# A hybrid encoder step on one core: x split once and kept in DRAM, GLU tiles in token order, row norms behind the products

**Profile.** One profiled execution on the slowest core, in us unless ns is written; L12 is line 12 of the kernel. 1 busy time (PEld: TensorE's weight loads), 2 busy tenths in 40 slices (PEclk: granted clock), 3 DMA queues, 4 the chain that ended last, 5 costly groups with the idle time before them and its releaser, 6 DMA issues.

```text
span 1270.0 us, 18373 instructions
## 1 busy us (share of the span) xinstructions
PE 1223.4 (96%) x6397; PEld 1021.7 (80%) x6397; DVE 958.5 (75%) x968; ACT 716.7 (56%) x882; POOL 406.9 (32%) x397
## 2 busy tenths in 40 slices
PE   6999988899999999889999999999999999999998
PEld 5887976778788888478888888888888888877886
DVE  5223866788794225879999999999999999986662
ACT  4213315656672122357778777877777777764221
POOL 1000006675142000034554445443554445530000
PEclk9999999999999999999999999999999999999999
DMA  7831001100244121489999999999999999975521
GB/s 261 170 63 28 14 18 59 34 24 5 79 153 173 67 69 47 149 292 381 375 378 382 381 375 364 377 378 380 385 397 386 406 401 397 397 292 200 166 92 58
DMA packets 79569, 287.45 MB, mean 226 GB/s; under 512 B 32865, under 2 KB 35617, under 8 KB 54175
## 3 DMA queue, kind: packets, MB, share of 16 engines
q1 hardware_dynamic: 69294, 268.93, 57.2%
q0 software_dynamic: 10224, 17.85, 3.7%
HBM read 275.60 MB, written 30.60 MB: 241 GB/s over the span
## 4 chain that ended last, share of the span: by engine, by line
PE 54%; DVE 3%; DMA 1%; issue 1%; ACT 0%; POOLq 0%; POOL 0%; SPq 0%; DVEq 0%; ACTq 0%
PE ps L463 17%; PE ps L465 17%; PE ps L464 17%; PE ps L1932 4%; PE ps L1939 1%; DVE whl L444 1%; DMA mem<-y_rows 0%; DMA mem<-h_rows,mem 0%; DVE mem L1768 0%; DVE mem L1871 0%; DVE mem L1870 0%; DMA y_rows<-mem 0%; PE ps L2294 0%; DVE mem L1760 0%; DVE ahl L444 0%
## 5 line engine op out<-in xcount | busy, mean ns | idle before, releaser
L444 DVE TENSOR_TENSOR whl<-mem,whl 128x2048 fp32r<-128x2048 f32 (+2 forms) x216 | 489.5, 2268 | 36.7 <-ACT whl L1199 25.5
L463 PE MATMUL ps<-whl,ahl 128*128 128x512 f32 x1136 | 449.5, 396 | 4.7 <-DVE ahl L444 2.6
L1199 ACT ACTIVATE whl<-mem 128x2048 fp32r<-128x2048 f32 x202 | 387.3, 1919 | 96.4 <-PE ps L465 96.4
L465 PE MATMUL ps<-whl,ahl 128*128 128x512 f32 x1136 | 437.6, 385 | 0.0
L464 PE MATMUL ps<-whl,ahl 128*128 128x512 f32 x1136 | 436.9, 385 | 0.0
L463 PEld LDWEIGHTS ps<-whl,ahl 128*128 128x128 f32 x1136 | 215.4, 190 | 46.3 <-DVE whl L444 3.9
L465 PEld LDWEIGHTS ps<-whl,ahl 128*128 128x128 f32 x1136 | 214.4, 189 | 43.8
L464 PEld LDWEIGHTS ps<-whl,ahl 128*128 128x128 f32 x1136 | 215.0, 189 | 39.5
L900 POOL DMA_INDIRECT y_rows<-mem x35 | 94.0, 2687 | 293.1 <-DVE mem L1808 292.3
L785 POOL TENSOR_SCALAR mem<-mem 128x1 f32<-128x1 f32 (+2 forms) x68 | 20.4, 301 | 393.3 <-ACT mem L976 362.0
L976 ACT ACTIVATE mem<-mem 128x1024 bf16<-128x1024 f32 (+1 forms) x54 | 49.1, 909 | 161.8 <-DVE mem L1717 97.1
(11 more groups left out here) (231 smaller groups left out, 1325.9 us busy)
## 6 DMA issues: line engine op xcount, KB each, us to landing
mem<-in_w_e_gate SPq DMA_DIRECT2D x66, 1024.0 KB, 8.0
mem<-in_w_e_up SPq DMA_DIRECT2D x66, 1024.0 KB, 7.9
mem<-in_w_e_down SPq DMA_DIRECT2D x66, 1024.0 KB, 8.0
mem<-in_x_prompt SPq DMA_DIRECT2D x24, 512.0 KB, 3.4
mem<-y_rows SPq DMA_DIRECT2D x16, 512.0 KB, 4.8
mem<-in_w_in SPq DMA_DIRECT2D x4, 1024.0 KB, 11.5
mem<-in_w_out SPq DMA_DIRECT2D x4, 1024.0 KB, 6.3
h_rows<-mem SPq DMA_DIRECT2D x8, 512.0 KB, 2.6
```

Of the source, the lines that this page charges most:

```text
L444: return which.tensor_tensor(out, full, hi.bitcast(F32), ALU.subtract)
L463: nc.tensor.matmul(out, act_hi, whl[:, 0, w_at], start=first, stop=False)
L465: return nc.tensor.matmul(out, act_lo, whl[:, 0, w_at], start=False, stop=last)
L1199: nc.scalar.activation(whl[:, 0, slot * CH:(slot + 1) * CH], raw[c], ACT.Copy).then_inc(s_mhi, jobs)
```

**Old kernel.**

| what | us |
|---|---|
| median of 3 runs | 1278.44 (1274.33 to 1278.86) |
| the profiled execution, its own time | 1271.74 |
| its span in the trace | 1270.0 |
| TensorE matmul busy in the span | 1223.4 (96%) |
| TensorE weight load busy | 1021.7 (80%) |
| VectorE busy | 958.5 (75%) |
| ScalarE busy | 716.7 (56%) |
| GpSimd busy | 406.9 (32%) |

**Reference program.**

```python
def rms_norm(x, g):
    y = x * rsqrt(mean(x * x, axis=-1, keepdims=True) + EPS)      # EPS = 1e-6
    return y * g

z = rms_norm(x, g_mix) @ w_in            # 1024 -> 512 q + 128 k + 128 v + 512 a + 512 b
q, k, v, a, b = split(z)
q, k = rms_norm(q per head, g_q), rms_norm(k per head, g_k)
u = a * sigmoid(b)
o = band_attention(q, k, v, ...)         # softmax with sinks, window 128, chunks of 64
c = causal_depthwise(u, w_dw, b_dw)      # width 31, then LayerNorm, swish, a 512 x 512 product
x = x + concat([rms_norm(o, g_oa), rms_norm(c, g_oc)]) @ w_out
x = x + moe_ffn(rms_norm(x, g_ffn), ...) # top 1 of 4 groups, top 2 of 8 experts, 32 experts
x = x + sigmoid(rms_norm(x, g_ple) @ w_ple_gate) * (p @ w_ple_proj)
# also returned: the last rows of k, v and u (30 rows of u, prompt and sample)
```

**Patch.**

1. Gains: the two gain vectors of x's norm and of the last stage's norm are no longer broadcast to all rows. They are loaded as 16 rows, turned once into columns, and applied to the weights where these are split.
2. Row norms: x goes unnormed through transposes and split. The factor of a row is applied behind the product, in the tanh's scale and one more VectorE operation of the GLU, in the copy of v, and, for q and k, through a changed epsilon of their own norm. The last stage does the same with its factor in the tanh's scale.
3. x in DRAM: after the first pass has used a tile, its two parts (1 MB) are stored, and the second pass loads them straight into place. Its reading, squaring, norming, turning and splitting of x are gone.
4. GLU: the first pass takes the tiles in token order. Each GLU tile is stored to DRAM and read back by phase. The convolution's groups now take every 32nd channel in place of 16 neighbouring ones.

```diff
+        XD = nc.dram_tensor("x_parts", (NT, P, 2, D), F32).ap()
+        UD = nc.dram_tensor("glu_rows", (SEQ, C), F32).ap()
 ...
+            def keep_parts(n):
+                sp.wait_ge(s_xl, 2 * n + 2)
+                sp.dma_start(XD[n], x_parts(n)).then_inc(s_xo[n % 2], 16)
+
+            def load_parts(t):
 ...
+                if t >= 2:
+                    sp.wait_ge(s_z, NT + t - 1)
+                sp.dma_start(x_parts(NT + t), XD[t]).then_inc(s_x[(NT + t) % 2], 16)
+
+            def glu_by_phase(t):
+                sp.wait_ge(s_u, t + 1)
+                sp.dma_start(UD[t * P:(t + 1) * P], u_tile[t % 2]).then_inc(s_uo, 16)
+                sp.wait_ge(s_uo, 16 * (t + 1))
+                n = P // PH
+                sp.dma_start(u_all[t * n:(t + 1) * n], UD[t * P:(t + 1) * P].rearrange("(p s) c -> p s c", s=PH)).then_inc(s_ui, 16)
 ...
-            for n in range(2, 2 * NT):
-                load_x(n)
-                if 2 <= n < 7:
+            for n in range(2, NT + 5):
+                if n < NT:
+                    load_x(n)
+                if n < 7:
                     load_chunk(n + 2)
+                if n - 2 < NT:
+                    keep_parts(n - 2)
+                if 0 <= n - 4 < TS:
+                    glu_by_phase(n - 4)
 ...
             def x_hi(n, half, b):
-                act.wait_ge(s_xt, 2 * n + half + 1)
+                act.wait_ge(s_xt, 2 * turned(n) + half + 1)
+                if 2 <= n < NT and half == 0:
+                    parts_out(act, n - 2)
                 nc.scalar.activation(ahl[:, n % 2, 0, half * C:(half + 1) * C], bank(b), ACT.Copy).then_inc(s_xh, 1)
 ...
-                nc.scalar.activation(pT[:, 0:C], bank(3 + 2 * (t % 2)), ACT.Tanh).then_inc(s_th, 1)
+                act.wait_ge(s_rs, t + 1)
+                nc.scalar.activation(pT[:, 0:C], bank(3 + 2 * (t % 2)), ACT.Tanh, scale=rsx[:, t:t + 1]).then_inc(s_th, 1)
 ...
+        def gained_lo(out, hi, full, k):
+            return nc.vector.scalar_tensor_tensor(out, full, gains[:, k:k + 1], hi.bitcast(F32), ALU.mult, ALU.subtract)
 ...
-            def x_norm(n):
-                dve.wait_ge(s_x[n % 2], 16 * (n // 2 + 1))
-                dve.wait_ge(s_rs, n + 1)
-                if n == 0:
-                    dve.wait_ge(s_gm, 16)
-                r = rsx[:, n:n + 1] if n < NT else rs2[:, n - NT:n - NT + 1]
-                nc.vector.scalar_tensor_tensor(xb[n % 2], xb[n % 2], r, gmix, ALU.mult, ALU.mult).then_inc(s_xn, 1)
 ...
             def ev(t):
-                if t < TS:
-                    out, gate, value = u_all[:, :, t, :], by_group_of(pT[:, 0:C]), by_group_of(bank(zb))
-                else:
-                    out, gate, value = u2, pT[:, 0:C], bank(zb)
-                nc.vector.scalar_tensor_tensor(out, gate, 1.0, value, ALU.add, ALU.mult).then_inc(s_u, 1)
+                if 2 <= t < TS:
+                    dve.wait_ge(s_uo, 16 * (t - 1))
+                out, gate, value = u_tile[t % 2] if t < TS else u2, pT[:, 0:C], bank(zb)
+                chain(nc.vector.tensor_scalar(pT[:, 0:C], pT[:, 0:C], 1.0, rsx[:, t:t + 1], ALU.add, ALU.mult))
+                nc.vector.tensor_tensor(out, gate, value, ALU.mult).then_inc(s_u, 1)
 ...
             def turn_phases(k):
-                pe.wait_ge(s_u, TS)
+                pe.wait_ge(s_ui, 16 * TS)
                 for i in range(4):
-                    rows = u_all[:, 4 * k + i, :, :].rearrange("p s c -> p (s c)")
+                    rows = u_groups[:, 4 * k + i, :]
 ...
-                if pair in (0, 2):
-                    pe.wait_ge(s_xl, 2 * n + pair // 2 + 1)
+                if pair == 0:
+                    pe.wait_ge(s_x[n % 2], 16 * (n // 2 + 1))
 ...
                 qkv(t + 1, 0)
                 qk_turned(t)
                 qkv(t + 1, 1)
-                x_turned(t, 1)
                 score(t, 0)
                 prob_transpose(t - 1, 1)
-                if t + 2 < NT:
-                    x_turned(t, 0)
                 qkv(t + 1, 2, (0,))
 ...
             def x2_transpose(t):
-                pe.wait_ge(s_3n, t + 1)
+                pe.wait_ge(s_x2, t + 1)
                 for h in range(2):
                     if t >= 1:
                         pe.wait_ge(s_3l, 2 * t + h - 1)
-                    transposes(0, h, xn3[t % 2], h).then_inc(s_3t, 1)
+                    transposes(0, h, R[:, t, :], h).then_inc(s_3t, 1)
```

More of the change, by code:

```diff
@@ L114, in build_step @@
         same = take(CG)
+        gains = take(2 * KD)
+        epsm = take(NT)
         assert top[0] <= CONST, top[0]
@@ L141, in build_step @@
         xb = [take(D) for _ in range(2)]
-        gmix = take(D)
+        spare = take(D)
+        u_tile = [spare[:, 0:C], spare[:, C:2 * C]]
         gqk = take(QW + KVW)
@@ L225, in build_step @@
         yb = [[take(D) for _ in range(2)] for _ in range(3)]
-        xn3 = [take(D) for _ in range(2)]
         fin = [take(D) for _ in range(2)]
         assert top[0] <= A0 + RAW_MOE
-        gple = mem[:, P:P + D]
         tg = [y, graw[:, 0:D]]
@@ L253, in build_step @@
         s_st = sem("conv_state_in")
-        s_gm = sem("mixer_gain_then_pointwise_bias_then_late_gains_in")
-        s_uo = sem("conv_state_out")
+        s_gm = sem("pointwise_bias_then_late_gains_in")
+        s_gn = sem("norm_gains_in")
+        s_gt = sem("norm_gains_turned_then_by_row")
+        s_uo = sem("glu_rows_out")
+        s_ui = sem("glu_rows_by_phase_in")
+        s_xo = [sem("x_parts_out_0"), sem("x_parts_out_1")]
         s_cv = sem("cache_v_in")
@@ L440, in mixer_hi, with gained_parts @@
             region_free(eng, j)
-            nc.scalar.activation(chunk_view(j, 0), buffer, ACT.Copy).then_inc(s_whi, 1)
+            hi = chunk_view(j, 0)
+            for at, k in gained_parts(j):
+                last = nc.scalar.activation(hi[at], buffer[at], ACT.Copy, scale=1.0 if k is None else gains[:, k:k + 1])
+            last.then_inc(s_whi, 1)
         def lo_part(which, out, hi, full):
             return which.tensor_tensor(out, full, hi.bitcast(F32), ALU.subtract)
+        def gained_lo(out, hi, full, k):
+            return nc.vector.scalar_tensor_tensor(out, full, gains[:, k:k + 1], hi.bitcast(F32), ALU.mult, ALU.subtract)
+        def gained_parts(j):
+            whole = slice(None)
+            if j < 4:
+                return [((whole, i), 2 * j + i) for i in range(2)]
+            if j in J_QKV:
+                k, h = 2 * J_QKV.index(j), C // 2
+                return [((whole, 0), k), ((whole, 1, slice(0, h)), k), ((whole, 1, slice(h, C)), k + 1), ((whole, 2), k + 1)]
+            return [((whole,), None)]
         def mixer_lo(eng, which, signal, j):
             eng.wait_ge(s_whi, lo_count(j))
-            lo_part(which, chunk_view(j, 1), chunk_view(j, 0), chunk_buffer(j)[0]).then_inc(signal, 1)
+            hi, lo, full = chunk_view(j, 0), chunk_view(j, 1), chunk_buffer(j)[0]
+            for at, k in gained_parts(j):
+                last = lo_part(which, lo[at], hi[at], full[at]) if k is None else gained_lo(lo[at], hi[at], full[at], k)
+            last.then_inc(signal, 1)
         def weights_ready(eng, j):
@@ L471, in x_source, with x_parts, parts_out, turned @@
             return a["x_prompt"][0, t * P:(t + 1) * P, :] if t < TS else a["x_sample"][0]
[L473 to L477, removed]
+        def x_parts(n):
+            return ahl[:, n % 2, :, :].bitcast(F32)
+        def parts_out(eng, n):
+            eng.wait_ge(s_xo[n % 2], 16 * (n // 2 + 1))
+        def turned(n):
+            return n if n < NT else n - NT
         def project_banks(i):
@@ L535, in load_x @@
                 t = n % NT
-                if n >= 2:
-                    if n < 20:
-                        sp.wait_ge(s_xt, 2 * n - 2)
-                    else:
-                        sp.wait_ge(s_x1, n - 19)
-                sp.dma_start(xb[n % 2][0:rows_of(t), :], x_phase(t) if n < NT else x_source(t)).then_inc(s_x[n % 2], 16)
+                if 2 <= n < NT:
+                    sp.wait_ge(s_xt, 2 * n - 2)
+                    sp.wait_ge(s_ss, n - 1)
+                elif n in (2 * NT, 2 * NT + 1):
+                    sp.wait_ge(s_xt, 2 * NT)
+                elif n > 2 * NT:
+                    sp.wait_ge(s_x1, n - 19)
+                sp.dma_start(xb[n % 2][0:rows_of(t), :], x_source(t)).then_inc(s_x[n % 2], 16)
+            def keep_parts(n):
+                sp.wait_ge(s_xl, 2 * n + 2)
+                sp.dma_start(XD[n], x_parts(n)).then_inc(s_xo[n % 2], 16)
+            def load_parts(t):
+                if t == 0:
+                    sp.wait_ge(s_z, TS)
+                    sp.wait_ge(s_xo[1], 16 * 4)
+                if t == 1:
+                    sp.wait_ge(s_z, NT)
+                    sp.wait_ge(s_xo[0], 16 * 5)
+                if t >= 2:
[7 more added lines that the diff above has]
+                sp.dma_start(u_all[t * n:(t + 1) * n], UD[t * P:(t + 1) * P].rearrange("(p s) c -> p s c", s=PH)).then_inc(s_ui, 16)
             def load_chunk(j):
```

(67 more changed lines are left out.)

128 lines of the change are left out of this document (44 added, 84 removed).

**After the run.**

| what | before, us | after, us |
|---|---|---|
| median, the two kernels timed together, 5 runs each | 1275.72 | 1287.84 |
| span of the profiled execution | 1270.0 | 1285.9 |
| TensorE matmul busy | 1223.4 | 1218.9 |
| VectorE busy | 958.5 | 924.4 |
| ScalarE busy | 716.7 | 705.5 |

The account below looks back on a forecast made before the run. In the q, k, v pass with attention, where the change removes most, TensorE and what it waits for were taken as the bound. Likeliest: 1278.4 - 11 (attention) - 3 (last stage) + 2 (added work) = 1266 us, range 1256 to 1278.

Parts of the forecast that it names:

- not moved: Kernel start and first pass: no change, as TensorE waits at the start for first weights too, then runs at full load.
- The way to the other side: First pass: in-order queue brings x tiles or high-part copies late, TensorE idles 2 to 3 us on eight tiles; slower: 0.07.
- Attention, forecast 10 to 12 us: q, k, v pass with attention: removing x's second reading, square, norm and turning saves 10 to 12 us in sum.
- 7 us "for certain": q, k, v pass: eight transposes per tile removed; four take about 0.4 us of TensorE's order, so eight tiles give about 7.
- TensorE's idle time in the stage: Attention stage: about 9 us of TensorE idling for the softmax, of which a third to a half was counted as gain.
- The work of the engines that feed the softmax: Attention: 2.6 us of VectorE and some 2 us of ScalarE per tile come off, saving 3 to 5 us of TensorE idling.
- The last stage, forecast 3 us: Last stage: transposes wait only for the experts' sum, not for square sum, root and norm; 3 us less, once.
- The charge of 1 to 3 us for added work: Chunk splits and the convolution's beginning: added transfers, GLU operations, weight instructions and strided rows, mostly beside TensorE, cost 1 to 3 us.
- the sum: Whole kernel: attention 11 us and last stage 3 us less, added work 2 us more, giving 1266 us from 1278.4.

Follow-up runs that it names:

- the second version: The changed kernel with its 22 small loads issued after the first pass and each GLU load by phase one tile later: 1264.29 us, ratio 0.9898.

**Why the prediction was wrong.**

**The outcome and its cause.** The changed kernel took 1287.84 us against 1275.72, a ratio of 1.0092 (1.0067 to 1.0117), where 1266 was forecast. The main cause is one wait of 20.6 us of TensorE in the first pass, ahead of the products of tile 7 (of tiles 0 to 8). The single in-order transfer queue had been put behind, mostly by waiting, for each GLU tile, until its store to DRAM had landed (43.4 us over eight tiles, 23.6 of them ahead of what follows). A block of 22 small loads, which takes 25 us to issue, therefore started at 90.05 instead of 65.83 us, and the sample tile behind it was issued at 115.01 instead of 90.59 us. ScalarE squares that tile before it makes the high parts of the tile ahead, so TensorE stood still. With only the block moved behind the pass the changed kernel took 1265.65 us. With only the GLU loads one tile later, so that the queue need not wait for a store, it took 1275.68, the block started at 75.89 us, and the wait was 7.8 us. The kernel before, with nothing of the change but its block held back to 89.23 us, took 1298.39 us with a new wait of 21.9.

**The step that failed** was to leave the first pass as it was ("not moved"), since TensorE was at full load there. Full load said that nothing waited, not how near the next wait was. The old trace had the answer. The queue was issuing almost without a gap from 65.46 to 91.17 us, and the sample tile came out of it just in time. Kernel before, on ScalarE, VectorE and TensorE:

```profile
95.53 1.06 ACT L976 ACTIVATE mem<-mem 128x1024 bf16<-128x1024 f32 x1 [6.74 <-DMA mem<-in_x_sample]
...
97.20 1.29 DVE L444 TENSOR_TENSOR ahl<-ps,ahl 128x512 fp32r<-128x512 f32 x2 [6.95 <-ACT ahl L990]
98.40 1.28 DVE L1360 SCALAR_TENSOR_TENSOR mem<-mem 128x1024 f32<-128x1024 f32 x1
...
99.79 1.04 PE L1939 MATMUL ps<-mem 128*128 128x128 f32 x8
```

The sample tile's square began at 95.53 us, after 6.74 us of idle time that ended on that very transfer. The first of tile 7's low parts was done near 97.9 us, about 2 us before TensorE, done with tile 6's products, began at 99.79 us to turn the sample tile; the norm of that tile had ended only 0.1 us before. After, the square began at 119.34 us, 23.8 us later; less some 2 us of slack, that is near the 20.6 us. The first pass came out 22.9 us longer. Besides that wait there are 1.0 us of shorter ones of the same kind, and the granted clock, 1.00 before, is 0.62 from 100 to 120 us and 0.87 from 120 to 140: from the start of this turning to the sixth product behind it, 3.6 us pass where 2.0 did.

**The way to the other side** was named (one queue, stores and the GLU round trip in order, x late), at 1286 us, close to what came. But it was sized as 2 to 3 us on each of eight tiles and given 7 chances in 100; what came was one wait of 20.6 us on one tile, and that 1286 is near 1287.84 is luck. The trace before had most of the parts of the price: the block's 25 us of issue, the sample load from its issue at 90.59 to the square at 95.53 us, and for a small store or load through DRAM 3.1 to 4.9 us to landing (the taps; a GLU store was waited for 4.9 to 6.9 us ahead of the block). The prediction goes by TensorE's idle time and puts no order of issue together.

**Attention, forecast 10 to 12 us, gained 8.7.** The mechanism was right. With the small loads moved the stage took 151.6 us; with the removed work put back as idle work it took 154.9 us (the transposes), 156.3 (VectorE's and ScalarE's work) and 159.9 (both), against 160.5 in the kernel before. The term that was mis-sized is the transposes: 7 us "for certain" from TensorE's order of work came to 3.3, or to 1.9 against a version with the same code in this stage and the same granted clock as theirs, 0.99. Against that version TensorE's busy time rises by 4.2 us while its idle time falls from 12.0 to 9.7, so part of the transposes fills time in which it would have waited. The prediction also took TensorE's idle time in the stage too small: about 9 us, where the kernel before has 14.0 (160.5 less 146.5 of busy time). The work of the engines that feed the softmax came to 4.7 us, or 3.3 against the second version, at a lower clock (0.97); 3 to 5 had been estimated.

**The last stage, forecast 3 us, gained 2.2** together with the experts. The chain is as the prediction had it: the turning waits only for the sum of the experts. Timeline of the kernel before and, below, of the changed kernel:

```profile
1156.59 1.06 PE L1939 MATMUL ps<-mem 128*128 128x128 f32 x8 [0.91 <-DVE mem L1878]
...
1159.59 0.47 PE L463 MATMUL ps<-whl,ahl 128*128 128x512 f32 x1
```

```profile
1171.68 1.23 DVE L1909 TENSOR_TENSOR mem<-mem 128x1024 f32<-128x1024 f32 x1
1173.01 1.06 ACT L1038 ACTIVATE mem<-mem 128x1024 bf16<-128x1024 f32 x1 [4.63 <-DVE mem L1909]
1173.06 1.06 PE L1966 MATMUL ps<-mem 128*128 128x128 f32 x8
...
1175.66 0.48 PE L489 MATMUL ps<-whl,ahl 128*128 128x512 f32 x1
```

The turning starts beside the square, not 3.6 us behind its start, and the first product comes 4.0 us after the last expert addition began, where it was 7.9 us (from 1151.72 to 1159.59). Some of this gain is lost ahead of that: counted from the slot-table products, the additions begin 1.9 us later than before. The low part of a last-stage weight chunk takes 2.48 us with its gain and took 2.29, on this path; that this explains the 1.9 us is an argument, not a measurement.

**The charge of 1 to 3 us for added work** was met at 3.1 us in the convolution's products: with the bias additions written in blocks the stage took 2.0 us less, and the additions 274 instead of 375 ns. The stored bytes cost nothing that shows at 1 MB a tile (with the small loads moved the first pass took 128.1 us, 129.3 before), but only just: with each tile's parts stored twice the kernel took 1284.64 us, 19 above the same kernel that stores them once.

**Without the wait the sum came close**: 1265.65 us measured with the small loads moved, against 1266. That it is so close is in part luck. The forecast took 12 us off a median of 1278.4; measured beside that version the kernel before took 1276.49 us, so 10.8 came off (8.7 in the profiled spans), with attention and the last stage below their terms and the first pass 1.2 us shorter where nothing was forecast.

**What to carry to other kernels.**

Read an in-order transfer queue as an engine of its own: list what it issues, how long the issue takes and when each load must be out, before a wait for a landing is put into it. An engine at 100% hides how near the next load is to being late, so ask for the slack of each load and not for the idle time. Small loads that nobody needs yet belong behind the last urgent one. A round trip through DRAM can be cut in two, the store now and the load a tile later: alone that took 12 us off the changed kernel (1287.84 to 1275.68). With both, this kernel took 1264.29 us, ratio 0.9898 (0.9854 to 0.9943), the lowest of the complete versions, though not told apart from the 1265.65 us with the small loads moved alone.

**What the hardware showed.**

- Issue time is not bytes: 22 small loads, of 1 to 256 KB each, held the queue for 25 us, while a store of 1 MB takes 0.43 us to issue (median). The four loads of the fine router weights, 32 KB each, took 11.04 us. Nor is it a constant: of these four equal loads one took 0.58 us and one 6.2, and what made the difference stays open. The Trainium skill, page "DMA: Bandwidth & Descriptors", section "Issuing engines are not separate DMA queues", calls the sequencer's time to start a transfer usually small beside the transfer. For these four loads the trace doesn't agree: 2.8 us of issue each on average, beside a median of 5.4 us from issue to landing.
- A vector addition of 128 x 128 from PSUM takes 274 ns with rows written and bias read in blocks of 16 elements, and 375 ns with a stride of 32 elements.
- GpSimd took 2949 ns for a product of 128 x 640 with both operands broadcast, VectorE 817.
